# Two-part fp16 operands in the output stage of a hybrid attention layer, with scales from sums of squares

## The chip, the cores and the metric

One core of one Trainium2 chip runs the whole layer in one program. The metric is device microseconds of that core for one execution; the time of a kernel is the median of its runs.

## The reference, cut

One layer with two request groups: 256 context tokens and 1024 latent tokens, model width 1024. After an adaptive RMSNorm one input projection feeds two attention branches of 8 heads of 64 (A: neighbourhood attention over a 2-D grid; B: sliding-window attention with grouped keys), their SiLU gates z and the merge gates g. The part that the change touches most is the end:

```python
def _merge(x, oa, za, ob, zb, ga, gb, gate, w_br_a, w_br_b, w_out):
    ya = (oa * jax.nn.silu(za)) @ w_br_a
    yb = (ob * jax.nn.silu(zb)) @ w_br_b
    h = jax.nn.sigmoid(ga) * ya + jax.nn.sigmoid(gb) * yb
    return x + gate * (h @ w_out)
```

It is followed by a final RMSNorm with a learned gain. w_br_a and w_br_b are 512 x 1024, w_out is 1024 x 1024, all float32.

## The kernel before, in words

The program has three stages in a row: a front stage (normalisation, values, keys for the branches), the attention stage `pairs` once for branch A and once for branch B, each over 4 pairs of heads with 9 steps a pair, and the last stage `finish`, which computes `_merge` and the final norm for all 1280 tokens in 5 chunks of 256 (`CHUNKS_`): the first chunk by hand, chunks 1 to 3 in a hardware loop, the last by hand again.

Precision is kept by splitting. A float32 operand is cut into a high part, rounded to the matmul's type, and a low part, the rest; `split_mm` (L104 to 109) then makes three products for every block of 128 rows: high by high, high by low, low by high. In the projections and in the last stage the type is fp32r, a 4-byte form. The attention probabilities (`ph`, `pl`) and the values are two-part fp16, summed by `weighted` (L973, matmul at L998). The high part is made by ScalarE with a Copy, the low part by VectorE, or by GpSimd, with a subtraction.

Attention stage. Each engine has its list of steps, and each works through its own list in order. In a step TensorE makes scores (L1229 in branch A, L1255 in B) into one set of PSUM banks, a unit of the gate projection (L108 into `d_ps_pairs`) and the attention sums of an earlier step. ScalarE's order in a step (L1462 to 1479) is: copy the lower half of finished sums (`low_half`, L1013), exponentials (`exps`, L1384, each with the reading of its sum), the high part of the probabilities (`upper`, L1404), a Tanh for the gates (`gate`, L1422), in branch A the high part of a weight tile (`tile_highs`, L1436), and the store of the gate to HBM (`gate_out`, L1412). VectorE's list (L1750 to 1773) has the minima of the scores (L1621 to L1643), the reciprocals (L1673 to 1679), the low part of the probabilities (`lower`, L1698), weight tiles (`tile_lows`, L1719), SiLU gates and the joining of the halves (`add_halves`). SyncE's queue (L1049 on) loads weight tiles into `wraw`, caches into `craw`, and issues for each step the two transposes of `ph` and two of `pl` (`turn`, L1130), which stand between the probabilities and `weighted`. Branch A also finds one scale for all values, `sc`, from the largest value over the partitions.

Last stage. The gated attention `og` = o * silu(z) comes in 4 pieces a chunk: VectorE multiplies (`gate_o`, L2195; in the first chunk `first_gated`, L1865) and makes the high part, GpSimd the low part. TensorE's `branch(j, br)` (L2121) makes 12 matmuls of 256 columns for each of 8 column blocks j and 2 branches: 192 in a chunk, into `b_ps`, two blocks of PSUM in turn. VectorE's `products` (L2235, the operation at L2250) multiplies by the merge gates and so frees the bank; GpSimd adds the two branches (L2105); ScalarE makes the high part `mg[0]` (L2063); GpSimd subtracts for the low part `mg[1]`. Then `output` (L2153, the matmul at L2157) multiplies the 8 merged blocks with the two-part w_out: per chunk 4 sums (2 tiles of 128 tokens by 2 halves of 512 columns) of 24 matmuls each. The last chunk cuts its last sum in two of 256 columns (`TAIL`). VectorE multiplies by the modulation gate (L2293) and adds x (L2295), and ScalarE and VectorE make the norm.

In the first chunk the weights are still arriving. 8 tiles of w_br and 8 of w_out, 128 x 1024 each, come through 4 staging buffers; each is split by `tile_high_f` (L1820, ScalarE) and `tile_low_f` (L1828, VectorE), and `EXTRA` and `LAST_WEIGHTS` say after which block. So in this chunk the output runs over the merged blocks k on the outside: for the first `BOTH_TILES` = 8 blocks all four sums get their 3 matmuls before the next block is touched. The first chunk's branch matmuls also surround the last two `weighted` of the attention stage.

Of the kernel before, what the change touches and what calls it, by code (L numbers as in the profile page):

```python
# [35 lines left out]
F32 = mybir.dt.float32  # L36
F32R = mybir.dt.float32r
F16 = mybir.dt.float16
UP = 32768.0
ALU = mybir.AluOpType  # L40
# [38 lines left out]
NT = 7  # L79
# [19 lines left out]
def in_slot(slot, units):  # L99

    return GATE_SLOT[:units].count(slot)

# [687 lines left out]
def pairs(nc, io, block, hm, ident, wt, wraw, craw, w_in, w_hi, w_lo, tiles, own, counts, earlier_stage, branch, earlier_sums=None, f=None):  # L790
# [18 lines left out]
    g_ps = o_ps[:, 1, :]  # L809
    vmax, ones, gm, g1, vs, gs, sc = (tiles[n] for n in ("vmax", "ones", "gm", "g1", "vs", "gs", "sc"))  # L810
# [162 lines left out]
    def weighted(pe, p, s):  # L973
# [8 lines left out]
        if n > 1:  # L982
            pe.wait_ge(o_done, n - 1)
        if s == 0 and A:
# [11 lines left out]
        for i, (v, probs, c0, nb) in enumerate(work):  # L996
            for part in range(2):
# [3 lines left out]
                               skip_group_check=True)  # L1001
        mm.then_inc(pv_done, 1)
# [39 lines left out]
    def _(sp):  # L1042
# [6 lines left out]
        def body(p, last):  # L1049
# [15 lines left out]

            def load_caches():
                for slot in range(2):
                    sp.wait_ge(g_out[slot], in_slot(slot, UNIT0[pb]) * 16)
                sp.dma_start(craw[:, 0:PAST], io["ck" + branch][p]).then_inc(craw_in, 16)
# [62 lines left out]
            for s in range(STEPS):  # L1132
# [175 lines left out]
    def _(act):  # L1308
# [6 lines left out]
        def body(p, last):  # L1315
# [108 lines left out]

            def tile_high(n):

                i = SPLITS[n][0] if not (last and n == 3) else 2
# [7 lines left out]
                act.wait_ge(sem, value)  # L1435
                act.activation(wt[:, SLOT[i], 0, :], wraw[:, :], ACT.Copy, scale=KEY_SCALE if A and i == 1 else 1.0  # L1436
# [7 lines left out]

            for n in range(NG):
# [16 lines left out]
            for s in range(STEPS):  # L1462
# [7 lines left out]
                upper(s)  # L1470
                if s == 0 and UNITS_AHEAD:
# [30 lines left out]
    def _(dve):  # L1502
# [7 lines left out]
        def body(p, last):  # L1510
# [198 lines left out]

            def tile_low(n):  # L1710

                i = SPLITS[n][0] if not (last and n == 3) else 2
                dve.wait_ge(w_hi, p * TILES + BEFORE + n + 1)
                if A and i == 1:
# [12 lines left out]

            for n in range(NG):
# [21 lines left out]
            for s in range(STEPS):  # L1750
# [17 lines left out]
                elif s > 0:  # L1768
                    tile_lows(s - 1)
                    if s >= 3:  # L1770
                        add_halves(dve, p, s - 3)
                if last and s in GATED_AT:
# [21 lines left out]
PIECES = 4  # L1794
GSLOTS = 4
# [24 lines left out]
def tile_high_f(act, f, m):  # L1820
# [4 lines left out]
    act.activation(weight(f, m, 0), weight_raw(f, m), ACT.Copy).then_inc(f["w_hi"], 1)  # L1825


def tile_low_f(dve, f, m):  # L1828

    dve.wait_ge(f["w_hi"], m - 1)  # L1830
    dve.tensor_tensor(weight(f, m, 1), weight_raw(f, m), weight(f, m, 0).bitcast(F32), ALU.subtract
# [694 lines left out]
```

## Time and profile before

| | us |
|---|---|
| median of three timed runs | 1107.0 |
| lowest and highest of them | 1105.31 and 1107.56 |
| the profiled execution, its own time | 1108.12 |
| its span in the trace | 1106.0 |
| busy in it: TensorE | 1063.2 (96%) |
| TensorE's weight loads (beside the matmuls) | 941.7 (85%) |
| VectorE | 768.0 (69%) |
| ScalarE | 555.5 (50%) |
| GpSimd | 104.9 (9%) |

Branch A's first projection starts near 126 us, branch B's near 533, and the first block of the last stage that is not mixed with attention sums at 881. The profile is one execution; its durations belong to it and not to the median. TensorE's matmuls are pipelined: the time from the start of one to the start of the next is its rate, and is shorter than the duration of one. In the rows PE is TensorE, DVE VectorE, ACT ScalarE, SP SyncE; ACTq and SPq are the DMA queues of the last two. "xl<-pl 128x256 f16" is a destination, a source and a shape; what stands in square brackets is the idle time of the engine before the row and what ended it. Rows of VectorE and ScalarE overlap by about 0.1 us.

### The profile page before, as it was taken

Reading aid. Unit: us, or ns where it says so; the run is one execution under the profiler, and the core shown is the slowest. Engines: PE = TensorE matmul, PEld = TensorE weight load, DVE = VectorE, ACT = ScalarE, POOL = GpSimd, SP = SyncE. Lnnn points to the kernel's source line nnn. Section 1 sums busy time; section 2 is a strip of 40 time slices with the busy share of each in tenths; the row PEclk is TensorE's granted clock in tenths of the full one; section 3 lists DMA queues with packets and bytes.
Section 4 is the critical chain, followed back from the end, with each engine's and each line's share of the span. In section 5 each row is a group of like instructions: output and inputs, shape, how many; then the busy total and the mean of one; then the engine's idle time right before and its main releaser. Section 6 shows DMA issues by size and latency. Waiting matters only on the chain.

```text
span 1106.0 us, 18405 instructions
## 1 busy us (share of the span) xinstructions
PE 1063.2 (96%) x6515; PEld 941.7 (85%) x6515; DVE 768.0 (69%) x1538; ACT 555.5 (50%) x1036; POOL 104.9 (9%) x115
## 2 busy tenths in 40 slices
PE   5999999999999999998999999989999899999997
PEld 4899888988988898888888888778887789899896
DVE  3669577867876786776788688688688776445443
ACT  4552347645653664565577477377466542212111
POOL 0000200000000000000000000000000165352430
PEclk9999999999999999999999999999999999999999
DMA  9826637964974797399498498669769995353530
GB/s 372 327 84 178 199 88 149 184 189 87 183 160 134 158 190 187 73 192 213 140 184 169 95 177 175 145 138 184 164 144 210 259 337 196 104 195 108 191 134 38
DMA packets 318862, 188.98 MB, mean 171 GB/s; under 512 B 255926, under 2 KB 298934, under 8 KB 317756
## 3 DMA queue, kind: packets, MB, share of 16 engines
q1 hardware_dynamic: 304812, 165.90, 62.0%
q10 hardware_dynamic: 13968, 22.03, 6.0%
q8 instruction: 47, 0.77, 0.3%
q14 instruction: 35, 0.29, 0.1%
HBM read 94.27 MB, written 32.78 MB: 115 GB/s over the span
## 4 chain that ended last, share of the span: by engine, by line
PE 62%; DVE 15%; DMA 8%; ACT 6%; SPq 6%; issue 4%; DVEq 0%; ACTq 0%
PE d_ps_pairs L108 15%; PE y_ps L2157 10%; PE s_ps_pairs L108 10%; PE b_ps L108 10%; PE o_ps_pairs L998 5%; PE v_ps L108 4%; SPq L1130 4%; DMA xl<-pl 4%; DVE pl L1698 4%; DVE mn L1621 3%; ACT pr L1384 2%; DMA xh<-ph 2%; ACT ph L1404 2%; PE s_ps_pairs L1255 1%; PE v_ps L398 1%
## 5 line engine op out<-in xcount | busy, mean ns | idle before, releaser
L108 PE MATMUL d_ps_pairs<-h,wt 128*128 128x384 f32 (+4 forms) x1848 | 353.6, 347 | 3.8 <-ACT craw L1422 3.0
L108 PEld LDWEIGHTS d_ps_pairs<-h,wt 128*128 128x128 f32 x1848 | 320.3, 189 | 26.8 <-issue 5.8
L108 PE MATMUL s_ps_pairs<-h,wt 128*128 128x512 f32 (+1 forms) x864 | 172.5, 357 | 0.0
L1384 ACT ACTIVATE pr<-s_ps_pairs,mx 128x896 f32<-128x896 f32 (+1 forms) x128 | 124.8, 978 | 79.4 <-DVE mx L1643 79.2
L108 PEld LDWEIGHTS s_ps_pairs<-h,wt 128*128 128x128 f32 x864 | 142.6, 190 | 22.0
L1698 DVE SCALAR_TENSOR_TENSOR pl<-pr,rden,ph 128x896 f16<-128x896 f32 (+1 forms) x128 | 140.2, 1116 | 26.7 <-DMA xl<-pl 17.3
L1404 ACT ACTIVATE ph<-pr,rden 128x896 f16<-128x896 f32 (+1 forms) x128 | 124.9, 1011 | 5.5 <-issue 2.7
L2157 PE MATMUL y_ps<-wo,mg 128*128 128x512 f32 (+1 forms) x504 | 113.2, 385 | 0.0
L2157 PEld LDWEIGHTS y_ps<-wo,mg 128*128 128x128 f32 x504 | 91.4, 188 | 20.5
L1621 DVE TENSOR_REDUCE mn<-s_ps_pairs 128x2 f32<-128x1024 f32 x64 | 78.1, 1221 | 26.9 <-PE s_ps_pairs L1258 23.9
L108 PE MATMUL b_ps<-og,wb 128*128 128x256 f32 x720 | 87.8, 282 | 0.2 <-DVE tp L2250 0.2
L108 PEld LDWEIGHTS b_ps<-og,wb 128*128 128x128 f32 x720 | 86.8, 188 | 0.6 <-issue 0.5
L1013 ACT ACTIVATE otmp<-o_ps_pairs 64x256 f32<-64x256 f32 (+1 forms) x72 | 29.2, 405 | 97.5 <-PE o_ps_pairs L998 80.6
L1879 POOL TENSOR_TENSOR og<-oz,og 128x512 fp32r<-128x512 f32 x4 | 5.1, 1287 | 721.7 <-DVE og L1872 721.7
L2250 DVE SCALAR_TENSOR_TENSOR tp<-gt,b_ps 128x256 f32<-128x256 f32 x68 | 27.3, 418 | 46.0 <-PE b_ps L108 35.0
L108 PE MATMUL v_ps<-wv,h 128*128 128x320 f32 x384 | 58.5, 310 | 0.3 <-DVE wv L661 0.3
L2063 ACT ACTIVATE mg<-tp 128x256 fp32r<-128x256 f32 x40 | 16.7, 418 | 81.7 <-POOL tp L2105 81.7
L108 PEld LDWEIGHTS v_ps<-wv,h 128*128 128x128 f32 x384 | 56.5, 188 | 0.9 <-issue 0.7
L2038 ACT ACTIVATE x_f<-y_f 128x1024 f32<-128x1024 f32 x9 | 9.5, 1060 | 77.9 <-DVE y_f L2295 77.9
L1436 ACT ACTIVATE wt<-wraw 128x1024 fp32r<-128x1024 f32 x36 | 38.1, 1057 | 17.7 <-DMA wraw<-in_w_ka 9.0
L2105 POOL TENSOR_TENSOR tp<-tp 128x256 f32<-128x256 f32 x40 | 35.5, 887 | 71.9 <-DVE tp L2250 71.5
L1422 ACT ACTIVATE craw<-d_ps_pairs 128x384 f32<-128x384 f32 (+4 forms) x77 | 37.6, 489 | 4.2 <-PE d_ps_pairs L108 2.2
(229 smaller groups left out, 1620.8 us busy)
## 6 DMA issues: line engine op xcount, KB each, us to landing
wraw<-in_w_gate SPq DMA_DIRECT2D x24, 512.0 KB, 4.4
gt<-gates_d SPq DMA_DIRECT2D x34, 256.0 KB, 4.9
wada<-in_w_mod SPq DMA_DIRECT2D x6, 1024.0 KB, 10.4
gates_d<-craw ACTq DMA_DIRECT2D x30, 192.0 KB, 3.1
oz<-gates_d SPq DMA_DIRECT2D x20, 256.0 KB, 4.8
oz<-o_d SPq DMA_DIRECT2D x20, 256.0 KB, 4.2
x_f<-in_x SPq DMA_DIRECT2D x10, 512.0 KB, 6.1
y<-y_f SPq DMA_DIRECT2D x9, 512.0 KB, 2.7
```

What stands on the lines that cost most here:

```text
L108: mm = eng.matmul(out, lhs(a, k), rhs(b, k), start=(k == 0 and i == 0), stop=(k == n_k - 1 and i == 2))
L998: mm = pe.matmul(o_ps[:, n % 2, c0 * P:(c0 + nb) * P], v.rearrange("p a c -> p (a c)"), probs(part), start=(part == 0 and (i == 0 or (s == ...
L1013: act.activation(otmp[0:HD, 0:cols], bank[HD:P, 0:cols], ACT.Copy).then_inc(ot_done, 1)
L1130: sp.dma_start_transpose(halves(part, n)[:, t, 0:k, :], src[:, t, 0:k * P]).then_inc(landed[t], 16)
L1384: act.activation(probs_run(s, t, pb * STEPS + s), scores_run(s, t), ACT.Exp, bias=mx[:, t:t + 1], scale=-1.0, accum_out=den[:, t:t + 1]).t ...
L1404: act.activation(ph[:, t, 0:blocks_of(s, t) * P], probs_run(s, t, pb * STEPS + s), ACT.Copy, scale=rden[:, t:t + 1]).then_inc(ph_done, 1)
L1422: act.activation(gst[:, slot, 0:n], d_ps[:, before % 2, 0:n], ACT.Tanh, scale=0.5).then_inc(tanh_done if is_silu(pb, u) else g_done, 1)
L1436: act.activation(wt[:, SLOT[i], 0, :], wraw[:, :], ACT.Copy, scale=KEY_SCALE if A and i == 1 else 1.0).then_inc(w_hi, 1)
L1621: dve.tensor_reduce(mn[:, 0:2], s_ps[:, :, :].rearrange("p (t b) c -> p t b c", b=2)[:, :, 0, :], AX.X, ALU.min).then_inc(m1_done, 1)
L1698: dve.scalar_tensor_tensor(out=pl[:, t, cols], in0=probs_run(s, t, pb * STEPS + s), scalar=rden[:, t:t + 1], in1=ph[:, t, cols], op0=ALU.m ...
L2105: pool.tensor_tensor(tp[j % 2][:, 0, :], tp[j % 2][:, 0, :], tp[j % 2][:, 1, :], ALU.add).then_inc(summed, 1)
L2157: mm = pe.matmul(out or y_ps[:, e, cols], mg[a][:, k, e * P:(e + 1) * P], wo[k][:, b, cols], start=(k == 0 and q == 0), stop=(k == KD - 1 ...
```

## The change

The last stage gets fp16 in place of fp32r for all its two-part operands: both parts of the 16 weight tiles, of `og` and of the merged blocks. Matmuls, their count and columns stay. Since fp16 has a small range, the operands are scaled:

- Scales are computed from the data. In branch A, ScalarE squares every half tile (128 x 512) of w_br and w_out, 32 of them, loaded for this alone by SyncE into a spare buffer (`load_half`, one a step behind the second transpose pair), and every finished SiLU gate piece, 24 of them; each Square leaves the sum over its row in a column. They stand in ScalarE's step between the high part of a weight tile and the store of the gate.
- In branch B, pair 0, these sums become factors: VectorE takes maxima, ScalarE one square root, TensorE a transpose and a spreading matmul of 3 columns into unused PSUM, VectorE seven small operations (`all_factors`, at the end of step 6). The root of a sum of squares is a bound of the largest element.
- The factors are given as scalar operands: to the Copy and the subtraction that split weights, to the product that makes `og` (it had `sc` there), to the Copy that makes `mg[0]`, and to the product of the output with the modulation gate, which undoes all of them.
- The low part of the merged blocks is made by VectorE (`merged_low`), behind the products of the next block; GpSimd keeps the sum of the branches.
- `BOTH_TILES` is 5: in the first chunk the last three blocks are worked off for tile 0 first, then for tile 1.
- Two more tiles of w_br get buffers of their own, so that the last two tile splits of branch B's last pair write straight into them. Buffers of the last stage keep their places and are half used.

```diff
+            def load_half(hh):
+                m, h = hh // 2, hh % 2
+                src = io["w_br"][m] if m < KD else io["w_out"][:, m - KD, :]
+                if hh > 0:
+                    sp.wait_ge(sq_sum, SQUARED.index(("w", hh - 1)) + 1)
+                sp.dma_start(half_raw[:, :], src[:, h * 512:(h + 1) * 512]).then_inc(pre_in, 16)
...
                 turn(s, 1)
+                if A and s >= 1:
+                    load_half(p * SAMPLES + s - 1)
...
+            def weights_square(hh):
...
+                act.wait_ge(pre_in, (hh + 1) * 16)
+                act.activation(junk[:, 0:512], half_raw[:, :], ACT.Square, scale=SQUARE_DOWN, accum_out=pre[:, hh:hh + 1]
+                               ).then_inc(sq_sum, 1)
+
+            def silu_square(u):
...
+                act.wait_ge(g_done, before + 1)
+                act.activation(junk[:, 0:n], gst[:, GATE_SLOT[before], 0:n], ACT.Square, scale=SQUARE_DOWN,
+                               accum_out=vmax[:, at:at + 1]).then_inc(sq_sum, 1)
...
+                if not A and p == 0 and s == 0:
+                    act.wait_ge(scale, SCALED + 2)
+                    act.activation(mx3[:, 0:3], mx3[:, 0:3], ACT.Sqrt).then_inc(scale, 1)
                 if s == 0 and UNITS_AHEAD:
                     gate(0)
                     gate_out(0)
                 gate(s + UNITS_AHEAD)
                 if A:
                     tile_highs(s)
+                    if s >= 1 and p * SAMPLES + s >= 2:
+                        weights_square(p * SAMPLES + s - 2)
                 gate_out(s + UNITS_AHEAD)
+                if A and is_silu(pb, s):
+                    silu_square(s)
...
-    act.activation(weight(f, m, 0), weight_raw(f, m), ACT.Copy).then_inc(f["w_hi"], 1)
+    act.activation(weight(f, m, 0), weight_raw(f, m), ACT.Copy, scale=f["fac"][:, OF_BRANCH if m < KD else OF_OUT]
+                   ).then_inc(f["w_hi"], 1)
...
-    BOTH_TILES = 8
+    BOTH_TILES = 5
...
-                pool.wait_ge(mg_hi, i * KD + j + 1)
-                pool.tensor_tensor(mg[1][:, j, :], tp[j % 2][:, 0, :], mg[0][:, j, :].bitcast(F32), ALU.subtract
-                                   ).then_inc(mg_lo, 1)
...
+        def merged_low(i, j):
+            dve.wait_ge(mg_hi, i * KD + j + 1)
+            dve.scalar_tensor_tensor(out=mg[1][:, j, :], in0=tp[j % 2][:, 0, :], scalar=f["fac"][:, OF_MERGED],
+                                     in1=mg[0][:, j, :], op0=ALU.mult, op1=ALU.subtract).then_inc(mg_lo, 1)
...
             for j in range(KD):
                 if not (first and j < 2):
                     products(i, first, j)
+                if j > 0 and not (first and j == 1):
+                    merged_low(i, j - 1)
...
-                    dve.tensor_tensor(y[:, e, half], y_ps[:, e, half], gate[:, half], ALU.mult).then_inc(gated, 1)
+                    dve.scalar_tensor_tensor(out=y[:, e, half], in0=y_ps[:, e, half], scalar=f["fac"][:, OF_RESULT],
+                                             in1=gate[:, half], op0=ALU.mult, op1=ALU.mult).then_inc(gated, 1)
...
-            own_f["mg"].append(sb(ctx, f"mg{n}", [P, KD, CT], F32R))
+            own_f["mg"].append(sb(ctx, f"mg{n}", [P, KD, CT], F16))
```

## Rows read from the trace of the kernel before

**Rows 1.** The page, part 1: busy time, share of the span and instructions of TensorE.

```profile
PE 1063.2 (96%) x6515; PEld 941.7 (85%) x6515; DVE 768.0 (69%) x1538; ACT 555.5 (50%) x1036; POOL 104.9 (9%) x115
```

**Rows 2.** Chain that ended last, last stage: start, duration, engine, tile, line, count.

```profile
881.04 5.75 PE b_ps L108 x48
886.80 8.87 PE b_ps L108 x72
895.67 22.47 PE y_ps L2157 x96
918.14 23.03 PE b_ps L108 x192
```

**Rows 3.** Timeline of TensorE, fp16 matmuls of branch B: start, duration, instruction, [idle before].

```profile
842.97 0.27 PE L998 MATMUL o_ps_pairs<-xh,vc_b 128*128 128x256 f16 x1 [0.93 <-DMA xl<-pl]
...
844.39 0.27 PE L998 MATMUL o_ps_pairs<-xl,v_b 128*128 128x256 f16 x1
...
560.57 0.39 PE L998 MATMUL o_ps_pairs<-xh,v_b 128*128 128x512 f16 x1
...
561.23 0.38 PE L998 MATMUL o_ps_pairs<-xl,v_b 128*128 128x512 f16 x1
```

**Rows 4.** Timelines of ScalarE and SyncE, a step of branch A's second pair.

```profile
299.57 0.35 ACTq L1412 DMA_DIRECT2D gates_d<-craw  x1
300.22 0.38 ACT L1013 ACTIVATE otmp<-o_ps_pairs 64x256 f32<-64x256 f32 x1 [1.07 <-PE o_ps_pairs L998]
301.54 1.01 ACT L1384 ACTIVATE pr<-s_ps_pairs,mx 128x896 f32<-128x896 f32 x1 [0.94 <-DVE mx L1643]
...
292.41 3.52 SPq L1130 DMA_TRANSPOSE xl<-pl  x2
```

**Rows 5.** DMA issues, whole span: queue, count, KB each, median us to landing.

```profile
gt<-gates_d SPq DMA_DIRECT2D x34, 256.0 KB, 4.9
...
craw<-in_cva SPq DMA_DIRECT2D x4, 256.0 KB, 3.3
```

**Rows 6.** Timelines of ScalarE and TensorE in branch A: exponentials' end, next scores.

```profile
369.81 0.20 ACT L1384 ACTIVATION_READ_ACCUMULATOR pr<-s_ps_pairs,mx 128x1 f32 x1
...
370.06 0.50 PE L1229 MATMUL s_ps_pairs<-kc,q 128*128 128x512 f32 x1
...
303.43 0.20 ACT L1384 ACTIVATION_READ_ACCUMULATOR pr<-s_ps_pairs,mx 128x1 f32 x1
...
304.73 0.40 PE L1229 MATMUL s_ps_pairs<-kc,q 128*128 128x512 f32 x1
```

**Rows 7.** Timelines of ScalarE and TensorE, step 0 of branch B's first pair.

```profile
548.59 0.57 ACT L1422 ACTIVATE craw<-d_ps_pairs 128x512 f32<-128x512 f32 x1
...
552.09 0.90 ACT L1384 ACTIVATE pr<-s_ps_pairs,mx 128x768 f32<-128x768 f32 x1 [0.41 <-DVE mx L1643]
...
549.87 4.44 PE L108 MATMUL d_ps_pairs<-h,wt 128*128 128x384 f32 x24
554.20 0.73 PE L1255 MATMUL s_ps_pairs<-kc,q 128*128 128x512 f32 x2
```

**Rows 8.** Timeline of ScalarE, last stage: the root of the normalisation.

```profile
921.15 1.28 ACT L2040 ACT_TABLE_LOAD   x1
922.45 0.29 ACT L2040 ACTIVATE norm_f<-norm_f 128x1 f32<-128x1 f32 x1
```

**Rows 9.** Timeline of VectorE in branch B: small operations, start of a step.

```profile
541.31 0.17 DVE L1675 TENSOR_SCALAR den<-den 128x4 f32<-128x4 f32 x1
...
593.50 1.23 DVE L1621 TENSOR_REDUCE mn<-s_ps_pairs 128x2 f32<-128x1024 f32 x1 [0.24 <-PE s_ps_pairs L1258]
```

**Rows 10.** Timeline of VectorE, end of the first chunk of the last stage.

```profile
908.88 2.32 DVE L1831 TENSOR_TENSOR wo<-craw,wo 128x1024 fp32r<-128x1024 f32 x1
...
915.41 0.84 DVE L2198 SCALAR_TENSOR_TENSOR oz<-oz,sc 128x512 f32<-128x512 f32 x1 [1.08 <-DMA oz<-gates_d]
...
922.52 0.74 DVE L2250 SCALAR_TENSOR_TENSOR tp<-gt,b_ps 128x256 f32<-128x256 f32 x2
```

More of the change, by code:

```diff
@@ L39 @@
 UP = 32768.0
+HALF_UP = 16384.0
+SUM_DOWN = 2.0 ** -24
+SQUARE_DOWN = 2.0 ** -16
+LEAST = 1e-13
 ALU = mybir.AluOpType
@@ L101, in in_slot @@
     return GATE_SLOT[:units].count(slot)
+SQUARED = [e for p in range(PAIRS) for s in range(STEPS)
+           for e in ([("w", p * SAMPLES + s - 2)] if s >= 1 and p * SAMPLES + s >= 2 else [])
+           + ([("g", silus(UNIT0[p] + s))] if is_silu(p, s) else [])] + [("w", PAIRS * SAMPLES - 1)]
 def split_mm(eng, out, lhs, rhs, n_k, first=0, last=None):
@@ L809, in pairs @@
     g_ps = o_ps[:, 1, :]
+    f_ps = o_ps[:, 1, 2 * P:4 * P]
+    pre, mx3, half_raw = tiles["pre"], tiles["mx3"], tiles["half"]
+    PRE, SCALED, FACTORS = 32, 7, 12
+    MAXIMA_AT, SPREAD_AT = 1, 3
+    pre_in, sq_sum = counts["pre_in"], counts["sq_sum"]
+    junk = tiles["rot_b"]
     vmax, ones, gm, g1, vs, gs, sc = (tiles[n] for n in ("vmax", "ones", "gm", "g1", "vs", "gs", "sc"))
@@ L983, in weighted @@
             pe.wait_ge(o_done, n - 1)
+        if not A and p == 0 and s == MAXIMA_AT + 2:
+            pe.wait_ge(scale, SCALED + 4)
+        if not A and p == 0 and s == SPREAD_AT + 2:
+            pe.wait_ge(scale, SCALED + 7)
         if s == 0 and A:
@@ L1001, in weighted @@
                                skip_group_check=True)
+        if not A and p == 0 and s == MAXIMA_AT:
+            pe.wait_ge(scale, SCALED + 3)
+            mm = pe.transpose(f_ps[0:3, 0:P], mx3[:, 0:3], ident[:, :])
+        if not A and p == 0 and s == SPREAD_AT:
+            pe.wait_ge(scale, SCALED + 5)
+            mm = pe.matmul(f_ps[:, 0:3], ones[0:3, :], mx3[0:3, 4:7], start=True, stop=True)
         mm.then_inc(pv_done, 1)
@@ L1068, in load_caches @@
                     sp.wait_ge(g_out[slot], in_slot(slot, UNIT0[pb]) * 16)
+                read = [i for i, e in enumerate(SQUARED) if e[0] == "g" and e[1] < silus(UNIT0[pb])]
+                if read:
+                    sp.wait_ge(sq_sum, read[-1] + 1)
                 sp.dma_start(craw[:, 0:PAST], io["ck" + branch][p]).then_inc(craw_in, 16)
@@ L1435, in tile_high @@
                 act.wait_ge(sem, value)
+                if last and n >= 2:
+                    act.wait_ge(scale, SCALED + FACTORS)
+                    act.activation(f["wb"][n - 2][:, 0, :], wraw[:, :], ACT.Copy, scale=f["fac"][:, OF_BRANCH]).then_inc(w_hi, 1)
+                    return
                 act.activation(wt[:, SLOT[i], 0, :], wraw[:, :], ACT.Copy, scale=KEY_SCALE if A and i == 1 else 1.0
@@ L1443, in tile_highs @@
                         tile_high(n)
+            if not A and p == 0:
+                weights_square(PRE - 1)
+                act.wait_ge(sq_sum, len(SQUARED))
             for n in range(NG):
@@ L1710, in tile_low @@
             def tile_low(n):
-                i = SPLITS[n][0] if not (last and n == 3) else 2
+                i = SPLITS[n][0]
                 dve.wait_ge(w_hi, p * TILES + BEFORE + n + 1)
+                if last and n >= 2:
+                    dve.scalar_tensor_tensor(out=f["wb"][n - 2][:, 1, :], in0=wraw[:, :], scalar=f["fac"][:, OF_BRANCH],
+                                             in1=f["wb"][n - 2][:, 0, :], op0=ALU.mult, op1=ALU.subtract).then_inc(w_lo, 1)
+                    return
@@ L1726, in tile_lows @@
                         tile_low(n)
+            if not A and p == 0:
+                all_maxima()
             for n in range(NG):
@@ L1794 @@
 PIECES = 4
+OF_BRANCH, OF_OUT, OF_SUMS, OF_RESULT, OF_MERGED = (slice(i, i + 1) for i in range(5))
 GSLOTS = 4
@@ L2216, in tail @@
                 dve.wait_ge(y_mm, i * 4 + 2 + q + 1)
-                dve.tensor_tensor(y[:, 1, cols], tail_ps[q], gate[:, cols], ALU.mult).then_inc(gated, 1)
+                dve.scalar_tensor_tensor(out=y[:, 1, cols], in0=tail_ps[q], scalar=f["fac"][:, OF_RESULT], in1=gate[:, cols],
+                                         op0=ALU.mult, op1=ALU.mult).then_inc(gated, 1)
                 dve.wait_ge(gated, i * 4 + 2 + q + 1)
@@ L2374, in build @@
                 ("vc16", [P, 8, 2, HD], F16), ("gap", [P, 512], F32), ("comb", [P, 2, NB + 2 * EDGE], F32))}
+        tiles["half"] = own_a["gap"]
         with ExitStack() as region:
```

80 lines of the change are left out of this document (60 added, 20 removed).

## The prediction, made before the changed kernel ran

> **What bounds the kernel now.** The page comes first: TensorE is busy 96% of the span [rows 1]. Then the chain of work that ended last, read from its end: from 881 us on it is TensorE alone, in blocks that follow each other without a gap [rows 2]. The last stage is therefore bound by the rate at which matmuls start, and that rate is to be read there: 192 branch matmuls of 256 columns in 23.03 us are 0.1199 us each, 96 output matmuls of 512 columns in 22.47 us are 0.2341 us each [rows 2]. Third come the timelines of the two attention stages, for the places where the change adds work to ScalarE and VectorE: how long ScalarE's exponentials end before TensorE needs them [rows 6], what stands around step 0 of branch B [rows 7], and where VectorE goes from one step into the next without a pause [rows 9].
>
> **fp16 halves in the last stage.** Every matmul stays, with the same columns and count; only the operand type goes from fp32r to fp16. The kernel has fp16 matmuls already: the attention sums of line 998, each with its own weight load. Fourteen of them with 256 columns start from 842.97 to 844.39, so 0.1092 us each; four with 512 columns from 560.57 to 561.23, so 0.220 us each [rows 3]. That is 0.0107 us less per branch matmul and 0.0141 us less per wide output matmul.
> - Branch: the 72 matmuls of the first chunk ahead of 881.04 gain nothing, because the attention matmuls between them wait for a transpose that no matmul speeds up. Left are 48 + 72 in the first chunk [rows 2] and 192 in each of four others: 888 x 0.0107 = 9.5 us.
> - Output: 96 wide ones in each of four chunks and 72 in the last, which has 48 narrow ones besides (the slices of TAIL): 456 x 0.0141 + 48 x 0.0107 = 6.9 us. The 512-column rate rests on three intervals; at twice the 256-column one, 0.2184 us, the output would give 7.7 us.
>
> Together 16.4 us. The Trainium skill, page "TensorE: Matmul & The Clock Gate", Back-to-back issue gap, gives N / 2.4 + 2.5 ns for a bf16 stream: 109.2 ns at 256 columns, as the rows have it, but 215.8 ns at 512, which no run of it here shows with enough intervals. By the page the output would give 8.9 us and the forecast would be 2 us lower.
>
> The other edits of this stage lie off TensorE. The low half of the merged rows moves from GpSimd (one add less in its queue) to VectorE, 40 times about the 0.41 us that a 256-column operation takes there (0.74 us for two in rows 10). In a chunk this is 3.3 us on an engine that works half of its 45 us; it lies beside matmuls. It is queued behind the products of the next block and waits for ScalarE's high half, so the products after it stand behind that wait; both ends have a block of matmuls of slack. The scalar operands and the scale of the result are folded into operations that exist: nothing.
>
> **The first chunk.** With five instead of eight blocks on both tiles, the output of tile 0 ends early, and the last weight half is needed sooner. Walked: output begins at about 894.2, the eighth block of tile 0 at 894.2 + 60 x 0.22 + 12 x 0.22 = 910.0. Now the last half ends at 911.2 (908.88 + 2.32, rows 10); its load is released by earlier halves, which move about 1 us forward with VectorE no longer waiting for GpSimd, so it comes at 909 to 910. I take 0, and 1.5 us as the other end. A handover costs more: VectorE stands in its queue behind the last gated piece, which waits for a DMA until 915.41 [rows 10], and needs 7.1 us from there for that piece, its copy and the four output pieces before it comes to the products of chunk 1 (922.52 - 915.41, rows 10). TensorE would finish the output at 915.2 and the first two blocks of chunk 1 at 920.4; the product that frees the bank comes, with the DMA 1.5 us earlier, at about 921.1. That is a wait of 0.7 us, and behind it 0.3 us in the fifth block, where two normalised tiles stand ahead: 1.0 us, bounds 0 and 2.5.
>
> **Sums of squares in branch A.** 32 weight halves (512 columns) and 24 gate pieces get a Square on ScalarE: 0.57 us for 512 columns of Tanh [rows 7] and 0.20 us to read the sum [rows 6], about 0.77 us each, 43 us in all. They stand after the step's Tanh, where ScalarE is idle before the low half (1.07 us) and before the exponentials (0.94 us) [rows 4]. Behind them are queued the gate store, the low half and the exponentials, for which TensorE's next scores wait. The weight half is loaded by SP behind the second transpose pair, at 295.93 in rows 4, without another queue being delayed but for one DMA issue. With a landing like that of the 256 KB of cached values, 3.3 us [rows 5], it is there at 299.3; square, store, gate square and low half take 0.77 + 0.35 + 0.77 + 0.38 = 2.3 us, so the exponentials start at 301.6 instead of 301.54. TensorE needs them between 0.05 us (370.06 against 370.01) and 1.1 us after their end [rows 6]; the tight steps are the first of each pair, where the loads are early. I take 0.5 us for the branch, between 0 and 16 us (0.5 us in each of 31 steps). 8 MB more DMA traffic is inside that bound.
>
> **Factors in branch B.** In step 0 ScalarE runs one Sqrt between exponentials and a Tanh. The trace shows one table load of 1.28 us ahead of Sqrt [rows 8]; going back to Tanh needs another: 2 x 1.28 + 0.29 = 2.9 us ahead of the Tanh at 548.59 [rows 7]. The unit at 549.87 waits for that Tanh, and the exponentials from 552.09 on free the banks for the scores at 554.20 [rows 7]. ScalarE has 0.41 us of idle time just before these exponentials, so TensorE loses 2.5 us (bounds 1.5 and 3). The Trainium skill, page "ScalarE: Activation LUTs", What ACT_TABLE_LOAD costs, adds a drain of about 1.38 us to every switch, which speaks against the change: it would make these two 5.3 us and the forecast 2.7 us higher. The rows have the Sqrt 0.02 us behind its load and no such pause, so they decide for me. Later VectorE gets seven small operations at the end of step 6, by a spacing of 0.2 us and 0.27 us where one waits for another (the small one of rows 9 takes 0.17 us): 1.4 us. The next step begins at 593.50 after 0.24 us of idle time, so 0.9 to 1.2 us reach TensorE, and two tiny matmuls add 0.2 us: 1.1 us in all. The other small maxima stand where VectorE has idle time; their price without cover would be 0.5 us.
>
> **The sum.** 16.4 - 1.0 (handover) - 0.5 (branch A) - 2.5 - 1.1 (branch B) = 11.3 us. The profiled execution took 1108.1 us, 2.1 us more than its span; it is 1.1 us above the median of the three timed runs, 1107.0. So 1096.8 us for it and 1095.7 us for the median.
>
> **The rivals.**
> 1. Exponentials late in branch A (the other side). If halves land as slowly as the 256 KB gates of the last stage, 4.9 us [rows 5], exponentials start 1.6 us late in the 21 steps that have both squares; less a slack of 0.65 us, the middle of rows 6, that costs 20 us: 1116 us. The gain is used up from a landing of about 4.5 us. For it speaks that the load shares its engines with transposes, against it the cached values' 3.3 us in the same stage. Chance 0.07.
> 2. Square is not in the same table as Exp and Tanh. Then 56 squares bring two loads of 1.28 us each, 143 us on an engine with 2 us idle per step: about 1200 us. The trace has no Square next to a Tanh that would tell. Chance 0.03.
> 3. fp16 does not run faster here (operands that other engines are writing, or rows read at another rate). Then only the costs remain, 5 us: 1112 us. Against it stand 128 matmuls of each form at line 998 in the same core. Chance 0.04.
> 4. VectorE, with the low halves in its queue, sets the pace of the handover in every chunk, or the weights of the first chunk come late: 1 us in each of four chunks and 1.5 us in the first, so about 1101 us. For it speaks the in-order wait, against it that chunks 2 to 4 now have over 3 us there. Chance 0.12.
>
> **How the numbers follow.** Chance of the forecast 0.74; its own range, by the bounds of the terms, is 1091.5 to 1100. The range 1090.5 to 1103 takes in rival 4 and part of the way to rival 1. Under 0.2% (2.2 us) a measurement of this kernel can't be told from no change. Faster: forecast, rival 4 and a little of rival 1, 0.87. Slower: rivals 2 and 3 and most of what is bad in 1, 0.09. The rest, 0.04, is no change.
>
> **What would show it.** Right: in the chain, blocks of 192 in 20.9 to 21.0 us and of 96 in 20.7 to 21.2 us, still without gaps; a stop of 2 to 3 us of TensorE at step 0 of branch B behind two table loads; branch A as long as before, to a microsecond; a wait of TensorE for a product of VectorE at the start of chunk 1 only. Wrong: fp16 blocks with the same length as now, table loads in branch A, scores in branch A waiting for ScalarE in most steps, or waits for VectorE's products in each chunk.

## The result, and the profile after

In 20 runs of each kernel the changed kernel took 1102.57 us (median; 1098.85 to 1108.39), the kernel before 1108.9 us (1105.31 to 1115.32). The ratio is 0.9941, with a 95% interval from 0.9926 to 0.9956: 6.5 us faster, between 4.9 and 8.2. Forecast were 11.3 us, 1.02%. The sign is right, the size is short by 5 us.

The profiled execution took 1100.51 us, its span is 1098.7. The page, part 1, to be held against [rows 1]:

```profile
PE 1049.0 (95%) x6518; PEld 879.1 (80%) x6518; DVE 788.3 (72%) x1589; ACT 600.3 (55%) x1151; POOL 69.4 (6%) x75
```

TensorE has 14 us less to do, ScalarE 45 us more (squares), VectorE 20 more, GpSimd 36 less. The chain of waits in the last stage (start, duration, block, count) answers to [rows 2]:

```profile
947.04 20.72 PE y_ps L2268 x96
967.76 20.96 PE b_ps L117 x192
...
1072.08 20.79 PE y_ps L2268 x120
```

Branch matmuls start every 0.1092 us (20.96 / 192), output matmuls every 0.2158 us (20.72 / 96). The stage is still bound by the start of matmuls, without a gap from chunk 1's second half on.

To see where the rest went I cut the executions at six marks that every trace has: ScalarE's copies of lower halves (`low_half`, line 1013 before, 1038 after). "Start" ends at the first of them, "A" at the eighth of branch A's last pair, "passage" at the first of branch B, "B" at the first of B's last pair, "4th" at the last of all; "last" is what follows. Each number is worked out from the timeline rows of these copies; four traces of each kernel (the three repeats are told below), in us:

| | start | A | passage | B | 4th | last | span |
|---|---|---|---|---|---|---|---|
| before | 171.56 | 347.25 | 45.82 | 259.73 | 56.72 | 224.92 | 1106.0 |
| before | 173.09 | 346.49 | 46.11 | 259.21 | 55.78 | 224.92 | 1105.6 |
| before | 173.80 | 345.27 | 45.75 | 260.44 | 56.28 | 225.06 | 1106.6 |
| before | 170.95 | 347.12 | 45.71 | 258.82 | 57.07 | 225.63 | 1105.3 |
| after | 175.26 | 348.11 | 48.32 | 261.10 | 56.41 | 209.50 | 1098.7 |
| after | 173.31 | 347.59 | 49.32 | 261.18 | 56.40 | 210.30 | 1098.1 |
| after | 172.12 | 349.52 | 48.79 | 259.06 | 56.63 | 210.18 | 1096.3 |
| after | 173.78 | 351.69 | 48.18 | 259.98 | 56.63 | 209.74 | 1100.0 |
| mean difference | +1.3 | +2.7 | +2.8 | +0.8 | +0.1 | -15.2 | -7.6 |
| forecast | 0 | +0.5 | +2.5 | +1.1 | 0 | -15.4 | -11.3 |

The last stage, the passage and branch B came out near the forecast. What is missing is 2.2 us in branch A and 1.3 us ahead of it.

The first mark holds a part of the change itself: two gate squares of ScalarE stand ahead of that copy. ScalarE's rows in after, then in before:

```profile
174.59 0.56 ACT L1481 ACTIVATE rot_b<-craw 128x426 f32<-128x426 f32 x1 [0.86 <-DVE craw L1780]
175.06 0.19 ACT L1481 ACTIVATION_READ_ACCUMULATOR rot_b<-craw 128x1 f32 x1
175.26 0.60 ACT L1038 ACTIVATE otmp<-o_ps_pairs 64x512 f32<-64x512 f32 x1
```

```profile
171.56 0.59 ACT L1013 ACTIVATE otmp<-o_ps_pairs 64x512 f32<-64x512 f32 x1 [0.88 <-DVE craw L1707]
```

In the four traces of after the copy starts 1.80 to 1.81 us behind the end of TensorE's sums, in the four of before 1.15 to 1.18, while TensorE's next scores come 4.8 us behind these sums in all eight. So 0.65 us of the 1.3 is the mark and costs TensorE nothing. With the ends of the sums as marks the start differs by 0.6 us, branch A by 2.9 and the passage by 3.2.

### The profile page after: what moved, and what is told of

Same layout as the page of the kernel before. It is cut to its first block, busy times and chain, and to the rows that moved or that the text cites. A ratio compares the mean times of both kernels' runs of the same rounds, so it can differ in the third digit from the quotient of the medians.

```text
span 1098.7 us, 18602 instructions
## 1 busy us (share of the span) xinstructions
PE 1049.0 (95%) x6518; PEld 879.1 (80%) x6518; DVE 788.3 (72%) x1589; ACT 600.3 (55%) x1151; POOL 69.4 (6%) x75
## 4 chain that ended last, share of the span: by engine, by line
PE 50%; DVE 17%; DMA 13%; ACT 7%; SPq 7%; issue 5%; POOL 0%; ACTq 0%; DVEq 0%
PE d_ps_pairs L117 12%; PE s_ps_pairs L117 8%; PE y_ps L2268 8%; PE b_ps L117 7%; DMA xl<-pl 6%; PE o_ps_pairs L1017 4%; SPq L1166 4%; PE v_ps L117 4%; DVE pl L1771 4%; DVE mn L1694 3%; ACT pr L1422 2%; ACT ph L1442 2%; DMA xh<-ph 2%; PE v_ps L407 1%; PE s_ps_pairs L1293 1%
## 5 line engine op out<-in xcount | busy, mean ns | idle before, releaser
L117 PE MATMUL b_ps<-og,wb 128*128 128x256 f16 x960 | 106.6, 273 | 4.1 <-ACT pr L1422 1.8
L117 PEld LDWEIGHTS b_ps<-og,wb 128*128 128x128 f16 x960 | 93.4, 98 | 17.1 <-ACT pr L1422 2.1
L2268 PE MATMUL y_ps<-wo,mg 128*128 128x512 f16 (+1 forms) x504 | 104.7, 369 | 0.3 <-DVE wo L1945 0.3
L2268 PEld LDWEIGHTS y_ps<-wo,mg 128*128 128x128 f16 x504 | 49.2, 98 | 54.2 <-issue 1.4
L2177 ACT ACTIVATE mg<-tp,fac 128x256 f16<-128x256 f32 x40 | 20.3, 508 | 66.3 <-POOL tp L2219 65.7
L1993 POOL TENSOR_TENSOR og<-oz,og 128x512 f16<-128x512 f32 x4 | 4.7, 1164 | 728.2 <-DVE og L1986 728.2
```

The costliest lines, as they stand in the source:

```text
L117: mm = eng.matmul(out, lhs(a, k), rhs(b, k), start=(k == 0 and i == 0), stop=(k == n_k - 1 and i == 2))
L2268: mm = pe.matmul(out or y_ps[:, e, cols], mg[a][:, k, e * P:(e + 1) * P], wo[k][:, b, cols], start=(k == 0 and q == 0), stop=(k == KD - 1 ...
```

## The experiments

**Two more looks at each kernel as it stands, and the last stage without its side work.** My theory after the first traces: the last stage gives its 15 us, the side work costs some 4, and the late start (3.7 us between the first two traces) is chance. Rivals: the change delays the start; or the squares cost more than one trace shows.

> The kernel before, unchanged, for a second trace. In the first trace of before the first lower half of branch A is copied at 171.56 us, in the trace of after at 175.26, although the change does nothing up to there. If the 3.7 us are chance of an execution (loads of the front stage that land early or late), this trace puts the copy anywhere between 171 and 176. If they belong to the change, it is at 171.6 within 0.5 us.

Measured: the first copy at 173.09 us, 1.5 us later than in the first trace of the same program. A spread of that size belongs to single executions. That the change does nothing up to the first copy is wrong: the first gate square starts at 167.18 us in the trace of after, 8.1 us ahead of it.

> The changed kernel, unchanged, for a second trace. If the late start of branch A is chance, the first lower half is copied anywhere between 171 and 176 us; if it belongs to the change, at 175.3 within 0.5 us. The rest should repeat: Tanh of branch B's step 0 some 7.5 us later than before relative to an equal start plus the start's own delay, 2.75 us of that behind two table loads, and the last stage 15.3 us shorter from the last attention sums on.

Measured: the first copy at 173.31 us, the last stage 14.6 us shorter than before's.

The kernel with constant scales:

```diff
-                if A and s >= 1:
-                    load_half(p * SAMPLES + s - 1)
...
+                f0, f1, f2 = 14400.0, 20400.0, 1.8e-7
+                for at, v in ((OF_BRANCH, f0), (OF_OUT, f1), (OF_SUMS, f2), (OF_MERGED, SUM_DOWN)):
+                    dve.memset(fac[:, at], v).then_inc(scale, 1)
```

> fp16 in the last stage as in the change, but its scales are constants in the program: the loads of half tiles, the 56 squares, the maxima, the root and the factors are left out. By my theory (the last stage gives 15.3 us, the side work in the attention stage costs 4.3, and what is missing from the forecast lies ahead of branch A and is chance): 15.3 us faster than before, ratio 0.986. If the change delays the start of branch A by itself (other addresses, longer program), 3.7 us less: 0.9895. If the squares delay more than the one trace shows, it is the distance to the changed kernel that grows, over 1.0%.

Measured: 1094.36 us, ratio 0.9858 (0.9836 to 0.9881), 15.7 us faster. Its trace: start 171.66, A 347.12, passage 45.75, B 260.16, last 211.03. So fp16 with its handover is worth what was forecast, and the whole distance to the changed kernel, 0.83% or 9 us (interval about 3 either way), is side work in the attention stage; the forecast had 4.1 for it.

**Only loads and squares.** The kernel before, with `load_half`, `weights_square` and `silu_square` as in the diff, and nothing that uses the sums.

> The kernel before with fp32r as it was, plus only the loads of 32 half tiles and the 56 squares in branch A; nothing uses the sums. By the forecast 0.5 us, by the trace of after some 0.8 us slower (0.4 in the steps, 0.4 at the passage to branch B): ratio 1.000 to 1.001. If the squares or their loads are what is missing from the gain, 4 us: ratio 1.004. If halves land too late and hold up the exponentials in most steps, 10 us or more: over 1.009.

Measured: ratio 1.0045 (1.0024 to 1.0067), 5 us slower; A 352.22, passage 46.82. My term of 0.5 us is too small by the most of this. Which part does it?

```diff
-                    sp.wait_ge(sq_sum, SQUARED.index(("w", hh - 1)) + 1)
+                    sp.wait_ge(pre_in, hh * 16)
...
-                        weights_square(p * SAMPLES + s - 2)
...
-                    silu_square(s)
```

> The kernel before plus only the 32 loads of half tiles in SyncE's queue (each behind the second transpose pair, each waiting for the one before to have landed); the squares are left out. Loads and squares together gave 1.0045 times the time of before, 5 us. If the loads do it, in SyncE's queue or on the DMA engines that they share with the transposes: 1.0035 to 1.0055, and TensorE's waits for the transposed low parts in branch A grow from about 6.5 us (two traces of before) to about 12. If ScalarE's squares do it: under 1.0010 and those waits stay below 8 us.

Measured: ratio 1.0032 (1.0013 to 1.0051), A 351.08, passage 49.62. This is a little under the range expected if the loads do it, and over that for squares; TensorE's waits for the low parts came to 9.6 us (rows below), not 12.

```diff
-                if A and s >= 1:
-                    load_half(p * SAMPLES + s - 1)
+                if A and p == 0 and s == 1:
+                    load_half(0)
...
-                act.wait_ge(pre_in, (hh + 1) * 16)
+                act.wait_ge(pre_in, 16)
```

> The kernel before plus all 56 squares on ScalarE, but only the first half tile is loaded and squared again and again; 31 loads are left out. If the loads do it: ratio under 1.0010 (my forecast had 0.5 us for ScalarE's part). If ScalarE's squares do it, late exponentials or late copies of lower halves: 1.0035 to 1.0055, with more of TensorE's waits for exponentials than the 1.4 us that all traces so far have in branch A.

Measured: ratio 1.0013 (0.9995 to 1.0031), A 347.78, passage 45.73: the stages of the kernel before. The small part that the ratio leaves to ScalarE is inside its interval.

What TensorE waited for in branch A (waits with TensorE's own line, total us, times, longest; window 155 to 530 us, or to 533 where a trace's last such wait ends later; each kernel's own line numbers). First the fourth traces of before and of after, then loads alone, then squares with one load:

```profile
PE o_ps_pairs L998 <- DMA xl<-pl: 6.5, 6, 2.1
PE s_ps_pairs L1229 <- ACT pr L1384: 1.4, 2, 1.2
```

```profile
PE o_ps_pairs L1017 <- DMA xl<-pl: 9.0, 7, 2.5
PE s_ps_pairs L1267 <- ACT pr L1422: 1.4, 2, 1.2
```

```profile
PE o_ps_pairs L1008 <- DMA xl<-pl: 9.6, 8, 2.1
PE s_ps_pairs L1250 <- ACT pr L1405: 1.4, 2, 1.2
```

```profile
PE o_ps_pairs L1008 <- DMA xl<-pl: 7.5, 7, 2.2
PE s_ps_pairs L1252 <- ACT pr L1407: 1.4, 2, 1.2
```

The wait for exponentials, which I had priced, does not change at all. The wait that grows is that of the attention sums for the transposed low parts: 6.2 us on the mean of four traces of before (4.9 to 6.9), 8.2 in four of after (6.9 to 9.6), 12.2 in the trace with squares and loads in the kernel before. The spread of single traces is wide: the ten traces of programs with all loads in SyncE's queue have 6.9 to 12.2 us (8.7 on the mean), the seven with one load or none 4.9 to 7.5 (6.6).

**Is it SyncE's queue or the traffic?** The changed kernel with each load but the first issued from ScalarE, behind the square of the half before it:

```diff
+                if hh + 1 < PRE:
+                    act.wait_ge(sq_sum, at + 1)
+                    act.dma_start(half_raw[:, :], src[:, h * 512:(h + 1) * 512]).then_inc(pre_in, 16)
```

> The changed kernel with the half tiles loaded from ScalarE's queue: each load is issued behind the square of the half before it, no longer by SyncE between two pairs of transposes; ScalarE gets 31 issues of about 0.35 us. If the loads in SyncE's queue are what branch A lost, 3 to 5 us come back: ratio to before 0.9895 to 0.9915. If the DMA traffic itself delays the transposes, wherever it is issued, or if ScalarE has no room for the issues: 0.994 or worse.

Measured: ratio 1.0079 (1.0051 to 1.0108), 15 us slower than the change; A 366.41. Its DMA issues (queue, count, KB, median us to landing), and below them the same rows of the change:

```profile
gap_a<-in_w_out ACTq DMA_DIRECT2D x16, 256.0 KB, 3.9
...
xl<-pl SPq DMA_TRANSPOSE x144, 3.9
```

```profile
gap_a<-in_w_out SPq DMA_DIRECT2D x16, 256.0 KB, 3.2
...
xl<-pl SPq DMA_TRANSPOSE x144, 3.6
```

And before the change:

```profile
xl<-pl SPq DMA_TRANSPOSE x144, 3.4
```

By issue and landing, all 32 loads are in flight together with transposes of a low part in the change as well as here. What differs is the queue and the moment: 1.3 to 3.2 us behind the last issue of low transposes in the four traces of after, 0.2 to 7.5 us here. The run does not tell these two apart. TensorE's waits in this run's branch A, up to 550 us:

```profile
PE o_ps_pairs L1017 <- DMA xl<-pl: 16.8, 9, 3.7
PE s_ps_pairs L1267 <- ACT pr L1422: 3.2, 6, 1.2
PE s_ps_pairs L117 <- DVE wt L1830: 1.7, 2, 1.6
```

So leaving SyncE's queue gave nothing back. Part of the 15 us is ScalarE's own: the exponentials cost TensorE 1.8 us more. Another part is the clock: behind waits for the low parts TensorE's granted clock is 0.50 for 3.4 us each from 189.5, 394.3 and 530.8 us on, the first two of them in stretches where the four traces of before have 1.00.

The traces settle the question better than this run. The second transpose of the low parts is issued 2.23 to 2.35 us behind VectorE's low part in the four traces of before, and 2.28 to 2.36 us in the four of after (means over branch A's 36 steps). So the loads do not hold up SyncE's issues. What grows is the time from issue to landing: 3.62 to 3.65 us for the low transposes of branch A before, 3.80 to 3.83 after, and 4.49 in this run.

**The loads inside the changed kernel.** The same edit as in the run with one load, on the change.

> The changed kernel with one load of a half tile instead of 32: all 56 squares, the root and the factors stay, 31 loads are left out and the first half tile is squared again and again. By the theory that the loads cost most of what branch A and the passage to branch B lost (5 us of the 9 between the changed kernel and the one with constant scales): ratio to before 0.9900 to 0.9915, branch A (first copy of a lower half to the last but one) near 347.2 us instead of 347.6 to 352.2 with loads. If ScalarE's squares are the cost: 0.9935 or more.

Measured: ratio 0.9900 (0.9876 to 0.9924), A 346.93. 31 loads less bring about 0.4%, 4.5 us, and branch A is as long as before. The passage took 50.28, longer than in any trace of after, though no late load stands in it: TensorE's stop at the root was 3.90 us, and its granted clock was 0.50 for 6.8 us from 555.7 us on.

**The root.**

```diff
-                    act.activation(mx3[:, 0:3], mx3[:, 0:3], ACT.Sqrt).then_inc(scale, 1)
+                    act.activation(mx3[:, 0:3], mx3[:, 0:3], ACT.Copy).then_inc(scale, 1)
...
```

> The changed kernel with a Copy in place of the square root, so that ScalarE needs no other table; the factors then follow the sums of squares themselves, which the last product undoes. Two table loads of 1.28 us go. If they cost what the trace of after shows at step 0 of branch B (2.75 us), the ratio to before is 0.9941 - 0.0025 = 0.9916; if the wait for the Tanh is replaced by another, 0.9935 to 0.9945.

Measured: ratio 0.9896 (0.9869 to 0.9923), passage 47.38. The ratio is 5 us better than the change's, where 2.75 were expected; the interval of this difference, about 3 us either way, holds that too, and the passage got shorter by 1.3 us against the mean of after. In the trace of after ScalarE's and TensorE's rows (start, duration, operation, idle time before) at step 0 of branch B read:

```profile
553.49 1.28 ACT L1539 ACT_TABLE_LOAD   x1
554.78 0.20 ACT L1539 ACTIVATE mx<-mx 128x3 f32<-128x3 f32 x1
555.00 1.28 ACT L1460 ACT_TABLE_LOAD   x1
556.30 0.60 ACT L1460 ACTIVATE craw<-d_ps_pairs 128x512 f32<-128x512 f32 x1
...
556.95 1.31 PE L117 MATMUL d_ps_pairs<-h,wt 128*128 128x384 f32 x6 [2.70 <-ACT craw L1460]
```

Two table loads and the root take 2.81 us, and TensorE stops for 2.70. In the four traces of after this stop is 2.70, 1.99, 2.39 and 2.98 us, 2.5 on the mean; in none of the four of before does it stand. The Trainium skill, page "ScalarE: Activation LUTs", What ACT_TABLE_LOAD costs, would have a drain of 1.38 us at each switch; the rows have 0.01 to 0.02 us between a load and its function, and the first table load starts 0.02 us behind the operation before it, so the trace disagrees with it here.

**The passage without late loads.** One load in each of nine steps instead of eight, so that the last stands in step 5 of branch A's last pair; the squares move with the loads, the one at the head of branch B too:

```diff
-                if A and s >= 1:
-                    load_half(p * SAMPLES + s - 1)
+                if A and 0 <= p * STEPS + s - 1 < PRE:
+                    load_half(p * STEPS + s - 1)
...
```

> The changed kernel with the same 32 loads, but one in each of the 9 steps of a pair instead of 8, so that the last is issued in step 5 of branch A's last pair and none stands ahead of the loads for branch B's first pair. If the passage to branch B loses by the loads that stand ahead of its caches, 1 to 2.5 us come back there (from 48.3 to 49.3 us down to 46.5 to 47.5, the root still in it): ratio 0.992 to 0.993. If the passage loses by the squares or by the root alone, it stays at 48.3 or more: 0.994.

Measured: ratio 0.9915 (0.9890 to 0.9941), passage 48.01; the 46.5 to 47.5 us expected did not come.

> The same, and a Copy in place of the square root as in the run without root (the factors follow the sums of squares themselves). Without root the ratio was 0.9896; with 1 to 2.5 us less in the passage 0.9875 to 0.9890; if the passage loses nothing by the loads, 0.9896 again.

Measured: ratio 0.9897 (0.9873 to 0.9921), passage 45.62, as before the change. The root is worth 2.4 us of the passage (48.01 against 45.62, one trace each). The late loads make 1.8 us where there is no root (47.38 against 45.62, the square at the head of branch B among it), 1.1 in the kernel before (46.82 with all loads and squares, 45.73 with one load), under 1 us where the root stands too. The ratios alone can't tell these runs from the change or from the run without root.

The two passages without root differ in TensorE's stop at the end of branch A; first with late loads, then without:

```profile
528.29 0.37 PE L1017 MATMUL o_ps_pairs<-xh,vc_a 128*128 128x256 f16 x1 [3.09 <-DMA xl<-pl]
```

```profile
528.75 0.27 PE L1017 MATMUL o_ps_pairs<-xh,vc_a 128*128 128x256 f16 x1 [2.18 <-DMA xl<-pl]
```

It is again the wait for transposed low parts, 0.9 us longer, and behind it the granted clock is 0.50 for 6.8 us in the first and for 3.4 us in the second. It is not branch B's cached values: in neither of the two does ScalarE wait for them. In the run of loads alone it does, and TensorE for the Tanh behind them, with no root in the program:

```profile
537.69 1.29 ACT L1343 ACTIVATE kc<-craw 64x512 fp32r<-64x512 f32 x2 [5.01 <-DMA craw<-in_cvb]
...
554.92 1.33 PE L114 MATMUL d_ps_pairs<-h,wt 128*128 128x384 f32 x3 [3.33 <-ACT craw L1443]
```

But in the four traces of after that wait for cached values is 0.55 to 1.98 us, in the four of before 0.19 to 1.52.

**The order in the first chunk.**

```diff
-    BOTH_TILES = 5
+    BOTH_TILES = 8
```

> The changed kernel with the first chunk's output in the order of before: all eight merged blocks for both tiles of tokens (8 in place of 5). The four sums then end within three matmuls of each other, and VectorE comes to the first chunk's output sums later: by the forecast's walk 1 to 3 us slower than the changed kernel, ratio to before 0.995 to 0.997. If VectorE stands behind the last gated pieces either way, no difference: 0.994.

Measured: ratio 0.9931 (0.9906 to 0.9956), last stage 211.28 against 209.93 us (mean of four). The ratio can't tell it from the change. TensorE's timeline at the end of chunk 0, this run first, then after:

```profile
905.68 20.92 PE L2268 MATMUL y_ps<-wo,mg 128*128 128x512 f16 x96
926.44 1.47 PE L117 MATMUL b_ps<-og,wb 128*128 128x256 f16 x12
931.05 1.24 PE L117 MATMUL b_ps<-og,wb 128*128 128x256 f16 x5 [3.14 <-POOL og L2209]
```

```profile
889.00 13.33 PE L117 MATMUL b_ps<-og,wb 128*128 128x256 f16 x120
902.16 15.75 PE L2268 MATMUL y_ps<-wo,mg 128*128 128x512 f16 x72
918.26 5.34 PE L2268 MATMUL y_ps<-wo,mg 128*128 128x512 f16 x24 [0.34 <-DVE wo L1945]
923.43 1.47 PE L117 MATMUL b_ps<-og,wb 128*128 128x256 f16 x12
926.10 4.10 PE L117 MATMUL b_ps<-og,wb 128*128 128x256 f16 x36 [1.19 <-POOL og L2209]
931.07 1.16 PE L117 MATMUL b_ps<-og,wb 128*128 128x256 f16 x9 [0.87 <-DVE tp L2368]
```

In both, chunk 1 first waits for GpSimd's low part of `og`. With eight blocks this wait is longer and swallows the one for VectorE's product.

**Is the late start the change's own?** By then the first copy lay at 171.2 to 175.8 us in five traces of programs with fp32r (the expectation below counts the constant-scale kernel among them as a sixth) and at 171.7 to 176.9 in nine with fp16.

> The kernel before, unchanged. In the traces so far the first lower half of branch A is copied at 171.2 to 175.8 us in the six programs whose last stage is fp32r (mean 172.7), at 171.7 to 176.9 in the nine with fp16 (mean 174.3). If that is chance, before and change have the same spread here too; if the change delays the start, before lies near 172.5 and below the change.

> The changed kernel, unchanged. Chance: first lower half anywhere from 171 to 177 us. A delay of its own: 174 to 176, later than before on the same chip. The stages behind it should repeat: branch A 347.6 to 349.3 us, passage 48 to 50 us, last stage near 210.

> As the first look at before in this group; chance: 171 to 177 us, a delay of the change's own: near 172.5.

> As the first look at the changed kernel in this group; chance: 171 to 177 us, a delay of its own: 174 to 176.

Measured, in this order: 173.80, 172.12, 170.95 and 173.78 us. Neither kernel is always the earlier one, so a delay of 3.7 us is excluded; a smaller one can hide in the spread of 2.9 us. The 0.65 us of the gate squares ahead of the copy, told above, are no chance: over all eighteen traces the copy comes 1.15 to 1.18 us behind the sums in the six without gate squares and 1.80 to 1.84 in the twelve with them.

## Why the prediction was right in sign and short in size

**The step that failed** is the term of 0.5 us for branch A. "8 MB more DMA traffic is inside that bound" put the loads at nothing of their own, without a walk of what they do to the transposes. Branch A got 2.7 us longer by the marks (2.9 by the ends of the sums), against the sign "as long as before, to a microsecond", and without 31 of the loads the changed kernel is 4.5 us faster. The bound of 16 us stood in the working, but not in the forecast's own range of 1091.5 to 1100 us.

**fp16 in the last stage: right, with two errors that cancel.** The branch gave 4 x 2.07 in full chunks ([rows 2] against 20.96) and 1.5 in the first, 9.7 us where 9.5 were forecast. The output gave 8.8 where 6.9 were: I took 0.220 us for a matmul of 512 columns from three intervals [rows 3], it is 0.2158. The Trainium skill, page "TensorE: Matmul & The Clock Gate", Back-to-back issue gap, has 215.8 ns by its formula N / 2.4 + 2.5, which it calls the gap of an isolated matmul, and 131 ns in a stream of weight loads and matmuls; the three full output blocks of 96, which are such a stream, agree with the formula and not with the 131 ns. The 8.9 us by the formula was the better term. Against it the handover cost 3.0 us and not 1.0, worked out from starts in the timeline above: output 902.16 + 72 x 0.2158 = 917.7 but goes on at 918.26; 12 branch matmuls would end at 924.74, the next starts at 926.10; 36 more would end at 930.03, the next starts at 931.07. That is 0.56 + 1.36 + 1.04, and each has its own cause in the rows. The 0.56 is the last weight tile's low part, which I had put at 0 with 1.5 as the other end. The 1.04 is the wait for VectorE's product, as forecast (0.7 and 0.3). The 1.36 was not walked: VectorE stands behind the last gated piece, which waits for its DMA [rows 10], as I had seen, but that piece also has a low part, which GpSimd makes and TensorE needs for the second branch of chunk 1. 18.5 - 3.0 = 15.5, and the stage gave 15.2 on the mean, 15.4 forecast: the sum came out by luck.

**Branch A: the wrong wait.** 0.5 us were forecast, 2.7 came, and loads with squares alone cost 5 us by their ratio. My working asked when the exponentials start [rows 4] and how much slack they have [rows 6]. Both were right: halves land in 3.1 to 3.2 us, as the cached values' 3.3 [rows 5], and TensorE's wait for exponentials stays at 1.4 to 1.6 us. What I did not walk is who else uses the DMA engines behind SyncE's queue. I wrote that the 8 MB were inside the bound; their price is on the transposes of the low parts, which were already what TensorE waited for longest in this stage, 6.9 us in the trace before. That wait stands in [rows 3] for branch B, at the head of a group that I read only for its rate. That these waits grew is counted; that they grew by the loads follows from the runs with one load, and from the landing of the transposes. Of the 2.9 us between the ends of the sums, 1.9 are idle time of TensorE (4.2 us on the mean before, 6.1 after), 0.4 are the clock, told next, and 0.6 stay unexplained.

What a stop costs is also more than its length. In the stop at the end of branch A, TensorE waited 2.26 us before and 2.84 after for the transposed low part. The stretches behind it (us; TensorE's busy time, others, granted clock, DMA share and GB/s) read in before and after:

```profile
523.90:526.00 2.10, 2.04 (x15) 1.77 (x16) 0.00 (x0) 0.00 (x0) 0.00 (x0) 0.71 0.93 357
526.00:528.00 2.00, 2.00 (x6) 1.58 (x6) 0.76 (x3) 0.40 (x2) 0.00 (x0) 0.50 1.02 401
```

```profile
528.40:531.20 2.80, 2.77 (x15) 2.07 (x16) 0.00 (x0) 0.00 (x0) 0.00 (x0) 0.50 0.89 305
531.50:537.00 5.50, 5.50 (x26) 4.52 (x25) 2.45 (x9) 2.64 (x7) 0.00 (x0) 1.00 1.02 332
```

Both kernels fall from 2.4 to 1.2 GHz (0.50 in the rows) for some 3 us at such a stop. This one is there in all eight traces and is no part of the difference. Two others are: in the fourth trace of after behind a wait of 2.23 us for low parts in branch A's first pair, and in the second behind the root's stop of 1.99 us. The rows of these two stretches:

```profile
188.90:192.30 3.40, 3.40 (x18) 2.74 (x17) 3.25 (x6) 2.36 (x6) 0.00 (x0) 0.50 1.11 205
```

```profile
554.40:557.80 3.40, 3.40 (x12) 3.40 (x13) 1.09 (x4) 2.67 (x6) 0.00 (x0) 0.50 0.57 176
```

At half the clock each is worth 1.7 us of TensorE at the full one (an estimate from these rows), and no trace of before has a low stretch at either place. The first is a third of what that trace's branch A, the longest of after, is longer than the mean of before.

**Branch B: near the forecast.** The root's stop is 2.5 us on the mean, as forecast, and the passage 2.8 us longer. The factors: seven small operations between VectorE's joining of halves and the next minima, here in the fourth trace of after:

```profile
602.90 0.16 DVE L1800 TENSOR_SCALAR mul<-o_ps_pairs 128x2 f32<-128x2 f32 x1
...
603.61 0.16 DVE L1808 SCALAR_TENSOR_TENSOR fac<-mul,sc 128x1 f32<-128x1 f32 x1
603.69 1.22 DVE L1694 TENSOR_REDUCE mn<-s_ps_pairs 128x2 f32<-128x1024 f32 x1
```

They take 0.8 us, and branch B is 0.8 us longer (1.1 forecast). This agreement shows little: traces of one program differ by 1.6 (before) and 2.1 us (after) in this stage, and no run left out the factors alone. The loads at the end of branch A, which the forecast had at nothing, cost up to 1.8 us of passage, through the transposes and the clock, in part under the root's stop.

**The rivals.** Late exponentials did not come, and neither did a table load between Square and Tanh, nor fp16 without effect. VectorE in each chunk did not either: from chunk 1's second half on there is no gap. Of that rival's second half, late weights of the first chunk, 0.56 us came. The nearest to what happened is the first rival's reason (the load shares its engines with transposes), with the wrong engine at its end and so at a quarter of the price or less.

**Still open.** Of the start, 1.3 us later on the mean of four traces, 0.65 is the mark, and the other 0.6 is not separated from chance. The ratio of the constant-scale kernel makes the side work 9 us, the marks make it 6.3 without the start; that lies just inside the ratio's interval of some 6 to 12, and no run tells which part of the rest is ScalarE's squares.

## What to carry to other kernels

A load into an idle queue and an idle buffer was not free here, since it shared the DMA engines with the transfer that the chain waits for: look for waits on a DMA in the stage, and put new traffic where there are none. Statistics that a faster data type needs are paid in the stage that gathers them; here they took back two fifths of what the type gave by the marks, more by the ratios. And at a handover walk every operand of the first matmul, not only the bank that it writes.

## What the runs showed of the hardware that was not expected

Two loads and a root that between them change the table twice cost 2.81 us, without a pause. Loads of 256 KB moved from SyncE's queue to ScalarE's took 3.9 us instead of 3.2 to land and slowed the transposes of SyncE's queue from 3.6 to 3.9 us: issued there, and at other moments, the same traffic was dearer, and the kernel 15 us slower, a part of it ScalarE's own and a part the clock's. And the start of branch A moves by 3 us between executions of one program (170.95 to 173.80 in four of before), nearly half of what the change is worth.
